# The place of four pooling matmuls, and of their copies, in the mixer of a macaron block

**Profiler page.** One profiled execution on the slowest core, in us unless ns is written; L12 is line 12 of the kernel. 1 busy time (PEld: TensorE's weight loads), 2 busy tenths in 40 slices (PEclk: granted clock), 3 DMA queues, 4 the chain that ended last, 5 costly groups with the idle time before them and its releaser, 6 DMA issues.

```text
span 2709.4 us, 36563 instructions; the slowest of 8 cores (2701.8 to 2709.4 us)
## 1 busy us (share of the span) xinstructions
PE 2455.8 (91%) x13096; PEld 1156.8 (43%) x13096; DVE 852.6 (31%) x1305; ACT 872.5 (32%) x1354; POOL 339.1 (13%) x646
## 2 busy tenths in 40 slices
PE   3987999889997899978999889998899988999898
PEld 1434444434444444444444444444444444444443
DVE  1144231342314413143231432324323242223422
ACT  2134231452315423063231622316214162141711
POOL 1110111101111011100111011110111101111010
PEclk9998999889998999989999899999999999999999
DMA  8984999739997399955999559994699946998475
GB/s 172 149 125 67 148 161 184 124 61 152 162 185 122 67 152 170 177 105 83 147 180 171 89 94 151 182 169 74 109 154 185 159 71 118 147 180 133 75 122 114
DMA packets 102174, 364.93 MB, mean 135 GB/s; under 512 B 11376, under 2 KB 11632, under 8 KB 101872
## 3 DMA queue, kind: packets, MB, share of 16 engines
q0 software_dynamic: 92448, 327.39, 74.5%
q1 hardware_dynamic: 9552, 35.18, 3.9%
HBM read 673.11 MB, written 16.78 MB: 255 GB/s over the span
## 4 chain that ended last, share of the span: by engine, by line
PE 82%; DVE 6%; ACT 5%; issue 5%; DMA 2%; DVEq 0%; ACTq 0%; SPq 0%; POOLq 0%
PE ps L652 23%; PE ps L656 22%; PE ps L668 11%; PE ps L684 8%; PE ps L694 3%; PE ps L760 2%; PE ps L835 2%; PE ps L626 2%; PE ps L848 2%; PE ps L714 2%; ACT PT L374 2%; PE ps L780 1%; DVE xn L447 1%; PE ps L803 1%; DMA xres<-x 1%
## 5 line engine op out<-in xcount | busy, mean ns | idle before, releaser
L652 PE MATMUL ps<-hT,wr 128*128 128x512 bf16 x2816 | 680.0, 385 | 25.4 <-DVE hT L453 16.1
L656 PE MATMUL ps<-hT,wr 128*128 128x512 bf16 x2816 | 672.7, 382 | 0.0
L275 POOL DMA_DIRECT2D wr<-w x640 | 337.8, 529 | 2333.9 <-PE ps L652 970.4
L482 DVE TENSOR_TENSOR hid<-sg,ps 128x512 bf16<-128x512 f32 x352 | 242.1, 688 | 948.1 <-PE ps L656 900.0
L314 ACT ACTIVATE sg<-ps 128x512 f32<-128x512 f32 x352 | 210.4, 598 | 832.4 <-PE ps L652 831.9
L652 PEld LDWEIGHTS ps<-hT,wr 128*128 128x128 bf16 x2816 | 276.9, 99 | 368.7 <-issue 47.8
L656 PEld LDWEIGHTS ps<-hT,wr 128*128 128x128 bf16 x2816 | 277.9, 99 | 340.5 <-issue 14.5
L668 PE MATMUL ps<-wr,hid 128*128 128x512 bf16 x1408 | 306.5, 379 | 0.0
L294 ACT ACTIVATE junk<-xres 128x1024 bf16<-128x1024 f32 x128 | 133.9, 1046 | 402.8 <-DVE xres L493 324.1
L684 PE MATMUL ps<-wr,hid 128*128 128x512 bf16 x1024 | 227.0, 379 | 0.0
L493 DVE SCALAR_TENSOR_TENSOR xres<-ps,xres 128x512 f32<-128x512 f32 x128 | 84.0, 688 | 406.0 <-PE ps L668 257.5
(11 more groups left out here) (63 smaller groups left out, 1564.9 us busy)
## 6 DMA issues: line engine op xcount, KB each, us to landing
wr<-w POOLq DMA_DIRECT2D x608, 512.0 KB, 8.3
xres<-x SPq DMA_DIRECT2D x8, 2048.0 KB, 29.4
y<-ostage SPq DMA_DIRECT2D x32, 512.0 KB, 9.9
wr<-w POOLq DMA_DIRECT2D x32, 256.0 KB, 8.0
etab<-biasT SPq DMA_DIRECT2D x1, 1024.0 KB, 10.8
gfin_s<-gfin SPq DMA_DIRECT2D x1, 512.0 KB, 5.4
poolw_s<-poolw POOLq DMA_DIRECT2D x1, 128.0 KB, 9.9
cb_s<-cb POOLq DMA_DIRECT2D x1, 64.0 KB, 5.8
```

The costliest lines, as they stand in the source:

```text
L275: e.dma_start(out=wr[:, u % NW, 0:width(u)], in_=w_h[u % UTILE, :, 0:width(u)]).then_inc(s_w[u % NW], 16)
L482: e.tensor_tensor(out=hid[:, j, :], in0=sg[:, j % 2, :], in1=bank[2 + j % 2], op=ALU.mult).then_inc(v_hid, 1)
L652: ins = e.matmul(bank[j % 2], lhsT=gw[:, c, lo:lo + 128], rhs=hT[:, c, :], start=(c == 0), stop=(c == NDC - 1))
L656: ins = e.matmul(bank[2 + j % 2], lhsT=uw[:, c, lo:lo + 128], rhs=hT[:, c, :], start=(c == 0), stop=(c == NDC - 1))
```

**Old kernel.**

| | before |
|---|---|
| time, median of 3 runs | 2716.04 us (2714.26 to 2717.39) |
| time of the profiled execution | 2710.99 us |
| its span, slowest core | 2709.4 us (cores 2701.8 to 2709.4) |
| PE (TensorE matmul) busy | 2455.8 us, 91% |
| ACT busy | 872.5 us, 32% |
| DVE busy | 852.6 us, 31% |
| mean granted TensorE clock, slowest core | 0.959 of full speed |

**Computes.**

```python
def hybrid_mixer(h, w_in, q_gain, k_gain, rel_bias, pool_w, pool_scale, w_out):
    proj = h @ w_in
    q = proj[..., :D_ATTN]                 # D_ATTN = 512
    k = proj[..., D_ATTN:2 * D_ATTN]
    v = proj[..., 2 * D_ATTN:3 * D_ATTN]
    u = proj[..., 3 * D_ATTN:]             # 512 pooled columns
    a = chunked_attention(q, k, v, q_gain, k_gain, rel_bias)   # q and k get an RMS norm per head of 64
    p = multiscale_pool(u, pool_w, pool_scale)
    return jnp.concatenate([a, p], axis=-1) @ w_out

def multiscale_pool(u, pool_w, pool_scale):
    # group g of 128 columns: trailing mean over 2, 4, 8 or 16 rows, minus the row itself
    ...
    y = jnp.einsum('bsgc,gcd->bsgd', d, pool_w.astype(jnp.float32)).reshape(B, S, D_POOL)
    return (y * pool_scale.astype(jnp.float32)).astype(u.dtype)
```

**Patch.** The loop over the four pooling matmuls becomes a function `pool(g)`. It is called ahead of row block `g` of V's second half (`uu == 1`). ScalarE's two loops are merged, so that it copies pooling group 0, V block 0, group 1, V block 1, and so on. The first half of V now comes directly behind the last sum of squares. Everything that is computed, every operation's size and every bank stays the same.

```diff
 # ScalarE
                 for g in range(4):
                     e.wait_ge(p_pool, 4 * i + g + 1)
                     e.activation(out=apT[:, 4 + g, :], in_=bank[6 + g % 2], func=AF.Copy,
                                  scale=prm[:, PSC + g:PSC + g + 1]).then_inc(a_pool, 1)
-                for ts in range(NS):
-                    e.wait_ge(p_v, 4 * i + ts + 1)
-                    e.activation(out=V[:, vbase + ts, :], in_=bank[ts], func=AF.Copy).then_inc(a_v, 1)
+                    e.wait_ge(p_v, 4 * i + g + 1)
+                    e.activation(out=V[:, vbase + g, :], in_=bank[g], func=AF.Copy).then_inc(a_v, 1)
 # TensorE
                 sums(7)
-                for g in range(4):
+                def pool(g):
                     e.wait_ge(v_dT, 5 * i + g + 1)
 
                     if g >= 2:
                         e.wait_ge(a_pool, 4 * i + g - 1)
                     e.matmul(bank[6 + g % 2], lhsT=poolw[:, g, :], rhs=dT[:, g, :], start=True, stop=True).then_inc(p_pool, 1)
+
                 for uu in range(2):
                     u = u0 + 6 + uu
                     loaded(e, u)
...
                         if uu == 0:
                             e.wait_ge(v_qk, 8 * i + 5 + ts)
+
+                        if uu == 1:
+                            pool(ts)
                         for c in range(NDC):
                             ins = e.matmul(bank[ts][:, uu * 256:(uu + 1) * 256], lhsT=hT[:, c, ts * 128:(ts + 1) * 128],
                                            rhs=w[:, c, :], start=(c == 0), stop=(c == NDC - 1))
```

**Effect.** New time over old: 0.9902, so faster.

| | before | after |
|---|---|---|
| times | 2714.26 to 2717.39 us | 2689.26 and 2689.35 us |
| ratio of the times, 95% interval | | 0.9902 (0.9873 to 0.9931) |
| profiled execution | 2710.99 us | 2689.26 us |
| its span, mean of the eight cores | 2705.2 us | 2683.6 us |
| mean granted TensorE clock, slowest core | 0.959 | 0.960 |

The kernel became 27 us faster by the times (19 to 34 us by the interval), 21.6 us by the mean span of the two profiles.

What follows compares the result with a forecast made beforehand. TensorE was taken to set the pace, held up by ScalarE once a tile. A tile falls from 13.5 to about 11.4 us (1.2 + 8.8 + 0.9 + 0.3 to 0.6), 17 us over eight: 2699 us, range 2688 to 2709.

Steps and rivals of the forecast that it cites:

- The main cause: Third pooling matmul's wait for a copy queued behind k's last logarithms and exponentials goes away: 19.3 us over eight tiles.
- copies that keep up and banks that are free: V's second half: pooling matmul and row block take 1.4 us of PE, two copies 1.24 us, so no bank wait.
- What the move costs at V's start: V's fourth row block waits little for k's last block to leave its bank, or some 0.5 us if blocks run faster.
- What it costs at the end: Last V copy can stand behind the last pooling copy: up to 0.64 us, 0.3 to 0.6 us in the tile's sum.
- The step that failed in size: Tile from first pooling matmul to first score: 13.5 us before, about 11.4 us after, with 8.8 us for V.
- A few us more: A shorter pause may leave a higher clock for V, worth a few us beyond the 17 us.
- The way to a slower kernel: ScalarE or banks lag in V's second half, PE stops briefly, V's clock drops: 3 us more a tile, 2740 us; slower 0.05.
- The 17 us that were forecast: Gain over eight tiles in pooling and V, at 2.1 us less a tile.

**Why the prediction was right in its direction and cause, and short in its size.**

- **The main cause.** PE no longer waits for the pooling copies behind k's norms. The third pooling matmul waited 2.27 us in the third tile, and the pooling matmuls 19.3 us in all, for a ScalarE that was busy with the logarithms and exponentials of k; now ScalarE is idle when the pooling outputs come. The stretch from the last sum of squares to the first attention score fell from 104.7 to 77.7 us (eight tiles, mean of eight cores). With the wait left in place but filled with unused matmuls, so that the clock no longer fell, it was 95.8 us: the last 18.1 us of the 27.0 are the wait. The kernel's time with it filled was 2706.8 to 2708.0 us in five of six runs (2733.8 us in the sixth; ratio to before over all six 0.9992, 0.9965 to 1.0019), still 18 us above the change. With a wait of 3 us put back ahead of V and all else as changed, the gain was gone (its fastest run took 2730.2 us, above the 2710.3 to 2718.2 us of the eleven runs of the kernel before beside it; ratio to before 1.0106, 1.0058 to 1.0155). The Trainium skill says in "TensorE: Matmul & The Clock Gate", section "Architectural detail: the array is 16× 32×32, not 1× 128×128", that ScalarE works strictly in order; the trace agrees, since a pooling output that was written by 861.72 us was copied from 863.18 us on, behind the last exponential of k.
- **The place is not all of it.** With the four pooling matmuls moved together between V's halves, where ScalarE is idle, and the old order of copies, the stretch took 87.3 us, so the place alone won 8.5 of the 18.1 us: four matmuls on two banks still waited 7.3 us for each other's copies. With the matmuls spread but the old order of copies it was 86.8 us, since the wait then turned up ahead of the first score. Only spreading and alternating copies together brought the other 9.6 us. The prediction had both, as copies that keep up and banks that are free.
- **What the move costs at V's start.** It was said that V's fourth row block might wait up to 0.5 us for k's last block to leave its bank. It waited 0.26 us in the third tile, and V's matmuls 2.5 us in the whole span. Right, though the sum had no term for it.
- **What it costs at the end.** 0.3 to 0.6 us a tile were set down for a last V copy that stands behind the last pooling copy. There was no such cost: pairs of copies come every 1.09 us, just as fast as PE makes their inputs, the last V copy starts 0.1 us after the last V matmul, and the first score waits 0.94 us as before. That the alternating order is needed for this was shown by taking it back alone: the first score then waited 2.11 us, and the kernel took 2704.3 to 2705.3 us in place of 2689.3.
- **The step that failed in size.** The sum kept 8.8 us for V, as measured behind the pause, and gave 11.4 us for a tile. It was 9.7. In that 8.8 us V ran partly at 1.2 GHz; with the pause filled, the same 64 matmuls took 7.15 us. "A few us more" for the clock was named but stood outside the sum. In the stretch it was worth 8.9 us over the eight tiles.
- **What the prediction did not see.** The clock's gain is not kept whole. The attention that follows took 191.3 us in place of 186.3, because more of it ran at 1.2 GHz (31.1 us in place of 15.4). With the pause merely filled, the attention took 190.9 us, so the loss does not need the new order. It does not need the full clock in V either: with the 3 us pause put back, V ran at 1.2 GHz for 43.1 us, and the attention still took 190.0 us. What sets the attention's clock stays open. The net gain of the clock is some 4 us by the spans (some 7 us by five of the six times with the wait filled): the kernel with the filled wait had a mean span of 2700.9 us, before 2705.2 us, with the change 2683.6 us. By these spans, one execution of each, 17.3 of the 21.6 us are the wait and the new order, 4.3 us the clock.
- **The way to a slower kernel** was that PE would stop for short times between V's blocks, at a lower clock. No pooling matmul waited at all, and the granted clock was 1.00 in all eight of these stretches on every core.

So 2699 us was forecast and 2689.3 us measured, at the low edge of the range of 2688 to 2709 us. The 17 us that were forecast are nearly the 18.1 us of the wait, in part by luck: 0.3 to 0.6 us a tile for the last copy stood in the sum and did not arise, and 0.3 us a tile for k's last bank arose and did not stand in it. The clock, left out of the sum, brings the trace's difference to 21.6 us. The times differ by 27 us, with an interval of 19 to 34 us; eleven later runs of the kernel before had a mean of 2714.1 us, 24.8 us above the change. The trace names no cause for what lies above 21.6 us, and the interval allows that there is none.

**What to carry to other kernels.**

When PE waits for a short copy on another engine, look at what stands ahead of the copy in that engine's queue; moving the producing matmul to a place where the engine has nothing queued can free the wait, if what comes in between does not depend on it. Where several such matmuls share few banks, spread them too (together they kept 7.3 us of waits here), and put the copies in the same order, so that the copy which releases the next stage does not stand behind others that nobody awaits. A stretch that runs behind a pause may be timed at the lower clock: before its time is carried over to a sum without the pause, read the granted clock in that very window, and then read it in the next stage too, where low clock can grow.

**What was not expected of the hardware.**

- A wait of PE of 2.27 us, with busy matmuls on both sides, was followed by 1.2 GHz inside the next 8.8 us of matmuls in most tiles, not in all: in 45 of 64 tiles of the eight cores before. On core 4 five tiles of eight have 0.87 or 0.88 and three have 1.00, under the same program. Nine unused matmuls in the wait gave 1.00 in all 64. The Trainium skill, in "TensorE: Matmul & The Clock Gate", section "What's actually happening", says that the clock is gated by how busy PE has been recently; for V these runs agree.
- Where V had no low clock any more, the attention had more of it. Over eight tiles and as a mean of the cores, it lasted 19.2 us in V and 15.4 us in the attention before, none and 31.1 us after, and none and 27.3 us with the filled wait. It is no simple exchange: with a 3 us pause ahead of V it was 43.1 and 24.3 us, and with the matmuls spread but the old order of copies none and 52.0 us. Why, no run here shows.
